# Past keys' logits earlier in the attention turn, with their moves split 7 and 9 over two queues

## The chip, the cores and the metric

One core of a Trainium2 chip runs the whole kernel. The metric is the device time in microseconds of one execution. The kernel before took 1530.39 us (median of three runs, 1528.37 to 1536.22).

## The reference

One inference step of a two-layer decoder, all in float32: an HGRN2 layer, then a stick-breaking attention layer, each followed by an MLP with squared ReLU. 512 prompt tokens and 8 sequences of 8 new tokens (64 sample tokens) go through together. The change touches the attention of the sample tokens to the 512 past positions of their sequence, whose keys and values lie in 4 pages of 128 rows:

```python
def stick_breaking(q, k, v, bias, q_offset):
    z = jnp.einsum('bqhd,bkhd->bhqk', q, k) * (HD_B ** -0.5)
    z = z + bias[None, :, None, None]
    mask = jnp.arange(Lk)[None, :] < (q_offset + jnp.arange(Lq))[:, None]
    u = jnp.where(mask, jax.nn.log_sigmoid(-z), 0.0)
    rev_excl = lax.cumsum(u, axis=3, reverse=True) - u
    A = jnp.where(mask, jnp.exp(jax.nn.log_sigmoid(z) + rev_excl), 0.0)
    return jnp.einsum('bhqk,bkhd->bqhd', A, v)
...
kv = rmsnorm(h, g_kv) @ w_kv          # new keys and values, also outputs
past_k = cache_k[page_table].reshape(Bs, -1, H_B, HD_B)   # 8 x 512 x 16 x 64
past_v = cache_v[page_table].reshape(Bs, -1, H_B, HD_B)
k_all = jnp.concatenate([past_k, k_new], axis=1)
q = (rmsnorm(h, g_mix[l]) @ w_q_b[j]).reshape(B, L, H_B, HD_B)
o = stick_breaking_blocked(q, k_all, v_all, sb_bias[j], past_len)
h = h + o.reshape(B, L, D_MODEL) @ w_out_b[j]
```

## The kernel before

Every product of the dense layers is made of three float32r matmuls (high by high, high by low, low by high), over 576 columns of tokens in two halves of 288. The five engines and the DMA queues of SP and POOL run programs written out by hand. Each executes in its own order and waits on semaphores by count; nothing reorders them.

Between the query projection and the output projection lie eight **turns**, `pair(j, ...)`, j = 0 to 7, on each engine. Turn j does two things side by side.

For the prompt, it handles head pair j: `keys_transposed`, `logits(j, g)` for three groups of query blocks, masks and reverse products on DVE (`mask`, `products`, `weights`), sigmoids on ACT (`gates`), the transposes of the weights (`weights_transposed`), and `weighted`. `new_rows`, `new_sums` and `new_values` are the attention of the sample tokens among themselves. `kv_fill(j + 1, k0, k1)`, inside a turn `fill(k0, k1)`, is the projection of the next pair's keys (parts 0 to 7) and values (8 to 15) into one accumulator, `acc[0]`. DVE frees it with `kv_copy(j + 1, 0)` (kf) and `kv_copy(j + 1, 1)` (vf). The weights come in one unit at a time: SP loads `kv_weights`, ACT makes the high part (`kv_split`), POOL the low part (`kv_low`), and SP may load the next unit only then.

For the samples, it handles one sequence s = j + 1 with all its heads. SP loads key pages (`key_page`, two buffers in Kp, 512 KB each). DVE transposes 32 by 32 blocks of a page into KX (`keys_turned(s, g)`, L2488). Sixteen DMAs of 64 KB each then move blocks between partitions, from KX to KT (`keys_moved(s, h)`, eight on SP, L540, and eight on POOL, L767), one such set for pages 0 and 1 (h = 0) and one for pages 2 and 3 (h = 1). KX and KT are single. So a set may be issued only when its pages are turned and the set before has been used by TensorE (zS_full). The transposes of the next two pages may run only once the moves have landed. `past_logits(s, h)` (L3339) are 16 matmuls on KT and on QB, the block of queries; they also need `fin_free`, the last copy out of the bank they write. After both halves ACT takes sigmoids (`past_gates`), DVE the reverse product and weights (`past_products`, `past_weights`), TensorE transposes them and multiplies them by the value pages Vp (`past_values`, L3355), DVE picks even and odd heads (`past_out_even`, `past_out_odd`, into Oc), and TensorE transposes Oc in the next turn (`past_finish`).

SP's program per turn is `pages_and_weights`: two key pages, `kv_store` (rows of keys and values, and two small stores of the sample rows), the second set of moves, four value pages, a weight unit, key page 2, the first set of moves of the next sequence, key page 3, a weight unit. The first sequence's pages are loaded and turned ahead of the turns. Its first set of moves waits for `unit_done`, the end of the query projection, as KT then lay over the operand xa of that projection.

## Time and profile before

| what | value |
|---|---|
| profiled execution | 1530.15 us, span 1528.1 us |
| mean granted TensorE clock | 0.982 |
| TensorE (PE) busy | 1447.9 us, 95% |
| VectorE (DVE) busy | 1142.5 us, 75% |
| ScalarE (ACT) busy | 765.0 us, 50% |
| GpSimd (POOL) busy | 383.5 us, 25% |
| DMA | 222.63 MB, mean 146 GB/s |
| PE busy, slices 18 to 26 of 40 | tenths 9 9 7 7 7 8 8 7 8 |

A slice is 38.2 us. The attention turns lie at 819 to 1110 us from the start of the span. "Granted clock" is the share of full speed that TensorE's throttle allowed. In a timeline a row is a run of equal instructions; the wait before it stands in brackets with what ended it. Rows of SP and of POOL's DMA are the time to issue a transfer, not to move its data.

### The profile page before, as it was taken

The page shows a single profiled execution, that of the slowest core. Times are in us where ns is not written, and L with a number is a line of the kernel's source. Part 1 is how long each engine was busy: PE and PEld are TensorE (multiplying, and loading weights), DVE is VectorE, ACT ScalarE, POOL GpSimd, SP SyncE. Part 2 cuts the span into 40 slices and gives each one's busy share as a digit, 9 for nine tenths or more (in the row PEclk, how much of TensorE's full clock was granted, in tenths as well). Part 3 has the DMA queues.
Part 4 walks back from the last instruction along what each step waited for, and adds up shares of the span by engine and source line. Part 5 has one row for each costly group of instructions (what it writes and reads, how often), then busy time and mean ns, then how long its engine had stood idle before and what let it go on. Part 6 is the DMA issues. An engine that isn't in the chain of part 4 may idle for free.

```text
span 1528.1 us, 32623 instructions
## 1 busy us (share of the span) xinstructions
PE 1447.9 (95%) x12792; PEld 1372.4 (90%) x12792; DVE 1142.5 (75%) x1847; ACT 765.0 (50%) x1168; POOL 383.5 (25%) x435
## 2 busy tenths in 40 slices
PE   8999999999999999999997788788899999999998
PEld 7999999989999999999995666667699999999998
DVE  8866666659998989889734566667669989899753
ACT  6444444436654646455512444445556546364543
POOL 3000000003223232322233343343142323223221
PEclk9999999999999999999997899999999999999999
DMA  6133333224777777777256777776236776778721
GB/s 188 56 86 86 86 85 86 86 86 103 160 175 155 181 152 156 179 161 164 89 159 185 214 229 230 220 225 214 76 104 147 164 180 151 163 170 173 159 83 63
DMA packets 247958, 222.63 MB, mean 146 GB/s; under 512 B 12364, under 2 KB 228500, under 8 KB 247828
## 3 DMA queue, kind: packets, MB, share of 16 engines
q1 hardware_dynamic: 157490, 155.74, 33.0%
q0 software_dynamic: 72256, 55.59, 21.7%
q10 hardware_dynamic: 18082, 9.48, 2.3%
q8 instruction: 92, 1.51, 0.4%
q14 instruction: 38, 0.31, 0.1%
HBM read 192.19 MB, written 11.80 MB: 133 GB/s over the span
## 4 chain that ended last, share of the span: by engine, by line
PE 80%; DVE 6%; SPq 4%; DMA 3%; issue 3%; ACT 2%; POOL 0%; DVEq 0%; ACTq 0%
PE acc L2823 21%; PE acc L3147 18%; PE pL L3147 12%; PE pMO L3147 12%; PE acc L3247 3%; SPq L540 3%; DMA KT<-KX 2%; PE pL L2944 1%; PE acc L3084 1%; DVE pg L2581 1%; PE pMO L3318 1%; PE acc L3355 1%; DVE KX L2488 1%; PE acc L3339 1%; PE pMO L3013 1%
## 5 line engine op out<-in xcount | busy, mean ns | idle before, releaser
L673 POOL TENSOR_TENSOR wlo<-wraw,whi 128x512 fp32r<-128x512 f32 x40 | 56.1, 1432 | 453.1 <-ACT whi L804 453.1
L2823 PE MATMUL acc<-xa_hi,whi 128*128 128x288 f32 x544 | 124.9, 311 | 0.6 <-issue 0.6
L890 ACT ACTIVATE hi<-wraw 128x1024 fp32r<-128x1024 f32 x60 | 63.7, 1062 | 107.2 <-DVE wraw L2005 106.9
L2823 PE MATMUL acc<-xa_hi,wlo 128*128 128x288 f32 x544 | 116.2, 295 | 0.0
L2823 PE MATMUL acc<-xa_lo,whi 128*128 128x288 f32 x544 | 115.8, 294 | 0.0
L873 ACT ACTIVATE hi<-wraw 128x1024 fp32r<-128x1024 f32 x60 | 63.7, 1061 | 101.8 <-PE acc L3147 101.5
L3147 PE MATMUL acc<-X_hi,hi 128*128 128x288 f32 x384 | 113.3, 295 | 0.7 <-DVE lo L2026 0.7
L3147 PE MATMUL acc<-X_lo,hi 128*128 128x288 f32 x384 | 113.4, 295 | 0.0
L3147 PE MATMUL acc<-X_hi,lo 128*128 128x288 f32 x384 | 113.3, 295 | 0.0
L2020 DVE TENSOR_TENSOR lo<-wraw,hi 128x1024 fp32r<-128x1024 f32 x60 | 73.3, 1222 | 40.0 <-ACT hi L873 40.0
L3147 PE MATMUL acc<-H_hi,hi 128*128 128x288 f32 x336 | 99.4, 296 | 1.3 <-DVE lo L2026 1.3
L3147 PE MATMUL acc<-H_lo,hi 128*128 128x288 f32 x336 | 99.2, 295 | 0.0
L3147 PE MATMUL acc<-H_hi,lo 128*128 128x288 f32 x336 | 99.2, 295 | 0.0
L2823 PEld LDWEIGHTS acc<-xa_hi,whi 128*128 128x128 f32 x544 | 85.5, 189 | 7.7 <-issue 5.3
L767 POOL DMA_DIRECT2D KT<-KX x128 | 63.0, 500 | 97.8 <-DVE KX L2488 63.3
L2823 PEld LDWEIGHTS acc<-xa_hi,wlo 128*128 128x128 f32 x544 | 87.1, 188 | 0.0
L2823 PEld LDWEIGHTS acc<-xa_lo,whi 128*128 128x128 f32 x544 | 86.9, 188 | 0.0
L739 POOL DMA_DIRECT2D wraw<-in_w_up_dram x32 | 40.7, 1272 | 152.6 <-DMA wraw<-in_w_up_dram 152.6
L3147 PE MATMUL pL<-X_hi,hi 128*128 128x288 f32 x256 | 76.0, 297 | 1.2 <-DVE lo L2030 1.1
L2026 DVE TENSOR_TENSOR lo<-wraw,hi 128x1024 fp32r<-128x1024 f32 x60 | 73.2, 1221 | 5.1 <-ACT hi L890 4.5
L3147 PE MATMUL pMO<-X_lo,hi 128*128 128x288 f32 x256 | 75.7, 296 | 0.0
L3147 PE MATMUL pL<-X_lo,hi 128*128 128x288 f32 x256 | 75.7, 296 | 0.0
(512 smaller groups left out, 4970.3 us busy)
## 6 DMA issues: line engine op xcount, KB each, us to landing
wraw<-in_w_up_dram SPq DMA_DIRECT2D x64, 512.0 KB, 6.6
wraw<-in_w_down_dram SPq DMA_DIRECT2D x64, 512.0 KB, 5.7
Kp<-in_cache_k_dram SPq DMA_DIRECT2D x32, 512.0 KB, 5.6
Vp<-in_cache_v_dram SPq DMA_DIRECT2D x32, 512.0 KB, 4.8
wraw<-in_w_in_a_dram SPq DMA_DIRECT2D x30, 512.0 KB, 5.0
wraw<-in_w_up_dram POOLq DMA_DIRECT2D x32, 256.0 KB, 4.8
S_even<-in_w_up_dram POOLq DMA_DIRECT2D x32, 256.0 KB, 6.9
S_odd<-in_w_up_dram POOLq DMA_DIRECT2D x32, 256.0 KB, 7.1
```

The source lines that it names most:

```text
L540: sp.dma_start(KT[32 * b:32 * b + 32, a], KX[32 * a:32 * a + 32, b]).then_inc(k_moved, 16)
L673: ins = pool.tensor_tensor(wlo[s][:, k:k + 2, :], wraw[s][:, k:k + 2, :], whi[s][:, k:k + 2, :].bitcast(F32), ALU.subtract)
L739: pool.dma_start(by_rows(G % 2)[:, 1, 0], w[:, 1, 1], accum_op=ALU.add).then_inc(row_sum, 16)
L767: pool.dma_start(KT[32 * b:32 * b + 32, a], KX[32 * a:32 * a + 32, b]).then_inc(k_moved_2, 16)
L873: act.activation(blocks4(hi02), by_rows(G % 2)[:, 0], ACT.Copy).then_inc(piece_hi, 1)
L890: act.activation(blocks4(hi31), by_depth(G % 2)[:, 0], ACT.Copy).then_inc(piece_hi, 1)
L2020: dve.tensor_tensor(blocks4(lo02), by_rows(G % 2)[:, 0], blocks4(hi02).bitcast(F32), ALU.subtract).then_inc(piece_lo, 1)
L2026: dve.tensor_tensor(blocks4(lo31), by_depth(G % 2)[:, 0], blocks4(hi31).bitcast(F32), ALU.subtract).then_inc(piece_lo, 1)
L2488: dve.transpose(KX[:, :, :, g % 2, :].rearrange("p b j k -> p j b k"), Kp[:, g % 2, :].rearrange("p (j b k) -> p j b k", b=4, k=32)).then_ ...
L2823: last = pe.matmul(acc[a][:, hf, 0:HALF], w[s][:, k, a * P:(a + 1) * P], x[k][:, hf * HALF:(hf + 1) * HALF], start=(k == 0 and n == 0), st ...
L3147: last = pe.matmul(out, w[i][:, k, :], x[:, k, slot, :], start=(k == 0 and m == 0 and i in (0, 1, 2, 4)), stop=(k == 3 and m == 2), skip_g ...
L3247: last = pe.matmul(acc[0][:, hf, 0:HALF], w[:, k, a * P:(a + 1) * P], x[:, k, hf * HALF:(hf + 1) * HALF], start=(k == 0 and m == 0), stop= ...
```

## The change

Nothing is computed differently. In each turn but the first, the first half of the next sequence's past logits comes right behind the first two parts of the fill. The second half comes behind `new_values`, no longer ahead of it, and the parts of the fill are cut in other places. On SP the second set of moves comes after the store of the key rows and ahead of the stores of value and sample rows. The sixteen moves of a set are dealt seven to SP and nine to POOL. DVE makes `k_low` and `q_low` ahead of `queries`, and turns key pages 2 and 3 ahead of `past_out_even`. In the arenas KT changes places with fg and pg, so that the first set of moves no longer waits for the query projection; all four pages of the first sequence are turned during it. In the first turn some steps change places too.

```diff
@@ -176,19 +176,20 @@
...
-        (kf, vf, khi, klo, qhi, qlo, kr, vr, sg, fg, pg, At1, KX) = arena(
+        (kf, vf, khi, klo, qhi, qlo, kr, vr, sg, At1, KT, KX) = arena(
...
-                 ("sg", [P, 2, 1280], F32), ("fg", [P, 2, 512], F32), ("pg", [P, 2, 512], F32), ("At1", [P, 512], F32),
+                 ("sg", [P, 2, 1280], F32), ("At1", [P, 512], F32), ("KT", [P, 4, NPAIR, 2, 32], F32),
...
-        (KT, sgS, fS, pS, ATp, pastO, newE, newO, QB, Oc, kvn, sN, fN, pN, dN, AN, qnew, At0) = arena(
-            xa_at, [("KT", [P, 4, NPAIR, 2, 32], F32), ("sgS", [P, 512], F32), ("fS", [P, 512], F32), ("pS", [P, 513], F32),
+        (fg, pg, sgS, fS, pS, ATp, pastO, newE, newO, QB, Oc, kvn, sN, fN, pN, dN, AN, qnew, At0) = arena(
+            xa_at, [("fg", [P, 2, 512], F32), ("pg", [P, 2, 512], F32), ("sgS", [P, 512], F32), ("fS", [P, 512], F32), ("pS", [P, 513], F32),
...
-        N_MOVE = 16 * 8
+        MOVES = [(a, b) for a in range(4) for b in range(4)]
+        SP_MOVES, POOL_MOVES = MOVES[:7], MOVES[7:]
@@ -535,9 +536,8 @@
...
                 wait(sp, zS_full, 2 * s + h)
-                for a in range(2):
-                    for b in range(4):
-                        sp.dma_start(KT[32 * b:32 * b + 32, a], KX[32 * a:32 * a + 32, b]).then_inc(k_moved, 16)
+                for a, b in SP_MOVES:
+                    sp.dma_start(KT[32 * b:32 * b + 32, a], KX[32 * a:32 * a + 32, b]).then_inc(k_moved, 16)
@@ -547,9 +547,11 @@
...
-            def kv_store(j):
+            def key_store(j):
                 sp.wait_ge(kr_done, j + 1)
                 sp.dma_start(k_out[:, :, bass.ds(j * P, P)], kr[:]).then_inc(kv_stored, 16)
+
+            def value_store(j):
                 sp.wait_ge(vr_done, j + 1)
@@ -569,8 +571,9 @@
...
                     key_page(j + 2, 1)
-                kv_store(j)
+                key_store(j)
                 keys_moved(j + 1, 1)
+                value_store(j)
                 value_pages(j + 1)
@@ -589,16 +592,16 @@
...
             key_page(0, 1)
+            key_page(0, 2)
+            key_page(0, 3)
+            keys_moved(0, 0)
             for a in range(2):
                 kv_weights(1, a)
-            key_page(0, 2)
-            key_page(0, 3)
-            sp.wait_ge(unit_done, U_OB)
-            keys_moved(0, 0)
-            value_pages(0)
-            keys_moved(0, 1)
             key_page(1, 0)
             key_page(1, 1)
+            sp.wait_ge(unit_done, U_OB)
+            keys_moved(0, 1)
+            value_pages(0)
             keys_moved(1, 0)
@@ -611,7 +614,8 @@
...
             panel(1, U_OB // 2 + 1, columns(1, lambda q: w_ob_v[:, 4 * q:4 * q + 4, :], 256))
-            kv_store(NPAIR - 1)
+            key_store(NPAIR - 1)
+            value_store(NPAIR - 1)
             for s in range(2):
@@ -762,14 +766,12 @@
...
                 wait(pool, zS_full, 2 * s + h)
-                for a in range(2, 4):
-                    for b in range(4):
-                        pool.dma_start(KT[32 * b:32 * b + 32, a], KX[32 * a:32 * a + 32, b]).then_inc(k_moved_2, 16)
+                for a, b in POOL_MOVES:
+                    pool.dma_start(KT[32 * b:32 * b + 32, a], KX[32 * a:32 * a + 32, b]).then_inc(k_moved_2, 16)
             kv_low(0, 0)
+            keys_moved(0, 0)
             kv_low(0, 1)
-            pool.wait_ge(unit_done, U_OB)
-            keys_moved(0, 0)
             keys_moved(0, 1)
@@ -2483,16 +2485,16 @@
...
                 if g % 2 == 0:
-                    wait(dve, k_moved, N_MOVE * (2 * s + g // 2))
-                    wait(dve, k_moved_2, N_MOVE * (2 * s + g // 2))
+                    wait(dve, k_moved, 16 * len(SP_MOVES) * (2 * s + g // 2))
+                    wait(dve, k_moved_2, 16 * len(POOL_MOVES) * (2 * s + g // 2))
                 dve.transpose(KX[:, :, :, g % 2, :].rearrange("p b j k -> p j b k"),
...
             for m in range(NB):
-                if m == NB - 2:
-                    keys_turned(0, 0)
-                    keys_turned(0, 1)
+                if m >= NB - 2:
+                    for g in range(2):
+                        keys_turned(0, 2 * (m - NB + 2) + g)
                 dve.wait_ge(unit_done, U_Q + m + 1)
@@ -2618,9 +2620,6 @@
...
             def pair(j, first, more):
-                if first:
-                    k_low(0)
-                    q_low(0)
                 mask(j, 0)
@@ -2655,15 +2654,14 @@
...
                 past_weights(j + 1)
+                k_low(j + 1)
+                q_low(j + 1)
                 if more:
                     queries(j + 2)
-                k_low(j + 1)
-                q_low(j + 1)
+                    keys_turned(j + 2, 2)
+                    keys_turned(j + 2, 3)
                 past_out_even(j + 1)
                 past_out_odd(j + 1)
-                if more:
-                    keys_turned(j + 2, 2)
-                    keys_turned(j + 2, 3)
                 kv_copy(j + 1, 1)
@@ -2722,16 +2720,16 @@
...
             queries(0)
-            keys_turned(0, 2)
-            keys_turned(0, 3)
             kv_copy(0, 0)
+            keys_turned(1, 0)
+            keys_turned(1, 1)
+            k_low(0)
+            q_low(0)
             dve.wait_ge(row_chain, 3)
...
             kv_copy(0, 1)
-            keys_turned(1, 0)
-            keys_turned(1, 1)
             pair(0, True, True)
@@ -3330,8 +3328,8 @@
...
             def past_logits(s, h2):
-                pe.wait_ge(k_moved, N_MOVE * (2 * s + h2 + 1))
-                pe.wait_ge(k_moved_2, N_MOVE * (2 * s + h2 + 1))
+                pe.wait_ge(k_moved, 16 * len(SP_MOVES) * (2 * s + h2 + 1))
+                pe.wait_ge(k_moved_2, 16 * len(POOL_MOVES) * (2 * s + h2 + 1))
                 pe.wait_ge(QB_ready, 4 * s + 4)
@@ -3372,40 +3370,37 @@
                 else:
                     past_finish(j)
                 fill(0, 2)
+                if not first:
+                    past_logits(j + 1, 0)
+                new_rows(j)
+                values_transposed(j)
                 if first:
                     past_values(0)
-                new_rows(j)
-                values_transposed(j)
-                fill(2, 3)
                 logits(j, 1)
+                fill(2, 4)
                 if first:
-                    fill(3, 4)
                     past_finish(0)
-                else:
-                    past_logits(j + 1, 0)
-                    fill(3, 4)
                 fill(4, 5)
-                if first:
-                    past_logits(1, 0)
                 weights_transposed(j, 0)
                 weights_transposed(j, 1)
                 new_sums(j)
                 logits(j, 2)
+                if first:
+                    past_logits(1, 0)
                 fill(5, 8)
+                new_values(j)
                 past_logits(j + 1, 1)
-                new_values(j)
                 weights_transposed(j, 2)
                 fill(8, 9)
                 weights_transposed(j, 3)
-                fill(9, 10)
+                fill(9, 12)
                 weights_transposed(j, 4)
-                fill(10, 11)
+                fill(12, 13)
                 weighted(j)
-                fill(11, 12)
                 past_transposed(j + 1)
-                fill(12, 14)
+                fill(13, 15)
                 past_values(j + 1)
-                fill(14, 16)
+                fill(15, 16)
             def ob_prompt_part(u, k):
@@ -3473,11 +3468,11 @@
...
             pe.wait_ge(acc_free[1], U_OB // 2 + 1)
-            kv_fill(0, 2, 8)
+            kv_fill(0, 2, 4)
             past_logits(0, 0)
-            kv_fill(0, 8, 13)
+            kv_fill(0, 4, 12)
             past_logits(0, 1)
-            kv_fill(0, 13, 16)
+            kv_fill(0, 12, 16)
             pair(0, True)
...
                 pair(j, False)
```

## Rows read from the trace of the kernel before

**Rows 1.** Windows of the attention: us, each engine's busy us (instructions), granted clock, DMA share, GB/s.
```profile
792.34:819.31 26.97, 19.15 (x130) 16.76 (x129) 8.32 (x21) 3.98 (x7) 10.46 (x18) 0.81 0.66 197
819.31:868.26 48.95, 35.64 (x304) 28.73 (x303) 27.26 (x49) 17.75 (x35) 17.96 (x28) 0.83 0.72 216
868.26:1048.44 180.18, 147.62 (x1333) 122.36 (x1331) 114.90 (x211) 86.39 (x170) 66.46 (x100) 0.93 0.73 221
1048.44:1078.84 30.40, 27.62 (x269) 23.23 (x268) 20.75 (x36) 17.03 (x34) 9.62 (x12) 1.00 0.45 142
```

**Rows 2.** Waits of TensorE, 792 to 1079: total us, times, longest.
```profile
PE acc L3339 <- DMA KT<-KX: 34.2, 9, 7.2
```

**Rows 3.** Timeline, TensorE, one usual turn: start, us, line, count, wait before it.
```profile
906.98 0.51 PE L3247 MATMUL acc<-xb_hi,whi 128*128 128x288 f32 x2 [0.70 <-DVE vf L2523]
...
911.35 1.07 PE L3339 MATMUL acc<-KT,QB 128*32 128x256 f32 x16
...
922.96 1.93 PE L3339 MATMUL acc<-KT,QB 128*32 128x256 f32 x16 [4.42 <-DMA KT<-KX]
...
930.48 0.66 PE L3305 MATMUL pMO<-ident,sg 128*128 128x128 f32 x4 [1.15 <-DVE sg L2589]
```

**Rows 4.** Timeline, the queue SP, the same turn and the next.
```profile
911.56 0.51 SPq L554 DMA_DIRECT2D out_dram<-vr  x1
...
914.09 5.26 SPq L540 DMA_DIRECT2D KT<-KX  x8
...
920.14 3.68 SPq L547 DMA_DIRECT2D Vp<-in_cache_v_dram  x4
...
934.70 0.34 SPq L531 DMA_DIRECT2D Kp<-in_cache_k_dram  x1
...
947.38 0.43 SPq L552 DMA_DIRECT2D out_dram<-kr  x1
```

**Rows 5.** Timeline, POOL, DVE and ACT, the same turn.
```profile
913.01 3.93 POOL L767 DMA_DIRECT2D KT<-KX  x8 [4.57 <-PE acc L3339]
...
920.14 2.91 POOL L753 TENSOR_TENSOR wlo<-wraw,whi 128x512 fp32r<-128x512 f32 x2 [3.20 <-ACT whi L1365]
...
926.26 2.37 DVE L2488 STREAM_TRANSPOSE KX<-Kp 128x1024 f32<-128x1024 f32 x2
...
939.28 0.35 DVE L2604 TENSOR_SCALAR Oc<-acc,even_odd 128x128 f32<-128x128 f32 x1 [5.09 <-PE acc L3355]
...
919.00 1.06 ACT L1365 ACTIVATE whi<-wraw 128x1024 fp32r<-128x1024 f32 x1
```

**Rows 6.** Timeline, TensorE, the seventh turn.
```profile
1063.21 1.07 PE L3339 MATMUL acc<-KT,QB 128*32 128x256 f32 x16 [0.77 <-DMA KT<-KX]
```

**Rows 7.** Timeline, TensorE, before and in the first turn.
```profile
802.20 0.85 PE L3247 MATMUL acc<-xb_hi,whi 128*128 128x288 f32 x2 [2.03 <-DVE kf L2523]
...
813.25 1.94 PE L3339 MATMUL acc<-KT,QB 128*32 128x256 f32 x16 [5.42 <-DMA KT<-KX]
...
850.48 1.93 PE L3339 MATMUL acc<-KT,QB 128*32 128x256 f32 x16 [7.22 <-DMA KT<-KX]
```

**Rows 8.** Timeline, SP and DVE, before the first turn.
```profile
802.93 5.26 SPq L540 DMA_DIRECT2D KT<-KX  x8
...
780.73 2.36 DVE L2488 STREAM_TRANSPOSE KX<-Kp 128x1024 f32<-128x1024 f32 x2
```

**Rows 9.** Operations of Kp and KT, 904 to 980; windows of the same turn.
```profile
DMA to landing us min/median/max: 3.7/5.7/6.1
...
L767 POOL DMA_DIRECT2D KT<-KX x32: 496/496/506, 913.0 to 968.3; - x32
...
904.53:909.50 4.97, 4.27 (x34) 3.53 (x33) 4.46 (x7) 3.93 (x6) 2.52 (x2) 1.00 0.00 0
...
909.50:938.00 28.50, 22.92 (x209) 19.23 (x211) 17.06 (x34) 13.33 (x29) 10.77 (x18) 0.88 0.93 278
...
938.00:940.83 2.83, 2.83 (x37) 2.16 (x30) 1.44 (x3) 0.00 (x0) 0.00 (x0) 1.00 0.00 1
```

## The prediction

> **What bounds the kernel now.** The profile was read in this order: the page's busy shares, where TensorE leads nearly everywhere; its forty slices, where the only low stretch of TensorE and of its clock is the middle, the attention; the waits of TensorE there; then the timelines of one turn, engine by engine. The reader should see first, in the table by stage, that the eight turns are not alike: 26.97 us lie ahead of the first, the first takes 48.95, the next five 180.18 together (36.04 each), the seventh 30.40 [rows 1]. The granted clock is 0.81 to 0.93 in the first three stretches and 1.00 in the seventh turn, which fetches no further key pages. So the bound is a wait, and the waits' table names it: past logits (L3339) stood 34.2 us for moved keys (KT<-KX) [rows 2]. In a usual turn (start T = 904.53, keys_transposed) the second past logits stand 4.42 us and then run at 1.93 us where the first half ran at 1.07; at 930.48 TensorE stands 1.15 for DVE's weights, at 906.98 0.70 for the copy of v [rows 3]. The queue rows say why the keys are late: first half logits only at T+6.8, then SP spends 911.56 to 914.09 on three stores before its eight moves (5.26 us), and the keys land 3.6 us after the last issue (919.35 to 922.96) [rows 3, 4].
>
> **The change, a usual turn.** Let v be the time after T at which DVE's copy of v frees the accumulator; before it is 2.2 (TensorE resumes at T+2.45).
> (1) Past logits of the first half now come right after fill(0, 2), 1.6 us behind v+0.25, so they start at v+1.9. Issuing engines follow 1.66 us after such a start (911.35 to 913.01) [rows 3, 5]: v+3.5. SP must also have issued the last weights, two pages and the key store, which it ended at T+7.0 (947.38+0.43, turn start 940.83) [rows 4].
> (2) Seven moves at 0.66 (5.26/8) are 4.6 us; nine on POOL at 0.50 are 4.5 [rows 4, 9]. With v near 4 the moves run T+7.5 to T+12.1 and land at T+15.7, against T+18.4 before.
> (3) On TensorE the past logits delay new_rows by 1.0 us; some of that is slack of DVE and ACT, and I add 0.35 to the end of the new copies on ACT (before 919.00, that is v+12.25) [rows 5]: v+12.6. new_values, now ahead of the second past logits, waits for it, 0.3 us, so these start at v+12.9 = T+17, after the keys. The key wait is gone; what is late next is the sample chain over ACT, a wait of about 0.6.
> (4) From second past logits to the turn's end the seventh turn took 15.63 (1063.21 to 1078.84, full clock) [rows 6]. Off go new_values, 0.3, and a wait for DVE's weights like the 1.15 of [rows 3], since three fills now precede it and DVE no longer stands 5 us before its transposes (2.37 at 926.26 [rows 5]): 14.0. Turn = v+26.9. With the old v of 2.2 that would be 29.1.
> (5) What sets v is the edit on DVE: the transposes of pages 2 and 3 move ahead of Oc and the copy of v. They wait for the first half's moves and for page 3. SP's route there: ACT's high weights from v+12.6, 1.06; POOL's low half 2.91; SP's weights, page 2 and moves: v+18.2 to v+22.8; page 3 at v+23.6 (0.8 after, as 934.70) [rows 4, 5]. The three stores and four value pages (2.5 + 0.8 + 3.68 [rows 4]) lie beside ACT and POOL: SP is done with them at about v+15.3, before 16.6. If that cover went, each us on SP is a us on v. Page 3 landed within 3.3 us before (engines idle from 938.00 [rows 9]); pages in general took 3.7 to 6.1, median 5.7. That gives v+26.9 to v+29.3. A transpose of 1.2, Oc's two operations 0.75 (939.28 [rows 5]) and the copy 0.7 follow: the next v is 2.7 to 5.1 and the turn 29.6 to 32.0.
> (6) The DMA engines give a second sum: 28.50 us at 0.93 in a turn, none before T+5 [rows 9]. If that lasts as long as now it ends at T+33.5, with 2.65 of DVE behind it; 26.9+v = turn and turn+v = 36.15 give 31.5. I take **31.0**, near both, v = 4.1: 5 x 31.0 against 180.18 is **-25.2**.
> (7) v = 4.1 makes a new wait of TensorE, T+1.5 to T+4.3. In the trace a wait of 2.03 was followed by pairs of 0.85 [rows 7], against 0.42 to 0.53 at full clock, waits of 0.70 and 1.15 were not. So it may bring a slow stretch in place of the one after 922.96. It costs nothing to 2.4 us a turn (2.4 as the estimate: the 1.93 of the past logits there stand against 1.07, and I double and add a half for the transposes and the fill behind them); the DMA engines run on meanwhile, so I take half a us, inside the 31.0.
>
> **Here a rule speaks against the change.** POOL's 32 issues took 496/496/506 ns, with DVE scanning and transposing beside them [rows 9]. The Trainium skill, "SBUF — State Buffer", its trap in which DVE blocks DMA, says that GpSimd can't write descriptors while DVE holds their shared port in a two-port mode, and such a DMA then waits until DVE's operation ends. By that rule nine moves on POOL are worse than eight, by up to one transpose of 1.2 us each time. In this trace no issue is stretched; going by it, I add nothing; by the rule a turn would be 31 to 32.
>
> **The start.** Pages 2 and 3 of the first sequence follow the transposes of 780.73 to 783.09 [rows 8]; moves (0,0) run 783.7 to 788.3 during the query units, since KT has left the query's operands and the wait for unit_done is gone; landed by 791. DVE turns pages 2 and 3 (2.4 us) until about 792.9, when the last query unit has just ended; its multiply and the query copies behind it end about a us later than now, beside kv_fill(0, 0, 4), which has TensorE until 795.5. The first past logits can't start before that fill's end and need not start later than now (they end at 802.20-2.03 = 800.17, so start at 799.1); I take 796.4, when the queries are in QB. Moves (0,1) follow 1.66 later, 798.1 to 802.7; SP has the value pages behind them now, not ahead. With the usual turn's 3.6 of landing they are there by about 805.3 to 806.3, and I take 805.3 since no 2 MB lie ahead (before: SP ended at 808.19, logits at 813.25 [rows 7, 8], 5.1 later). TensorE keeps a wait near 1 us for the copy of k in between. Second past logits 805.3, end 806.3, four fills at 0.8: the first turn starts at 809.5, not 819.31: **-9.8**. Bounds: -6 if the moves still take 5.1 to land and the clock stays low, -12 if not one wait remains.
> **The first turn.** DVE comes free about 2.5 us late for the copy of v (pages of the second sequence are turned first), ACT ends its gates at 816.2, the past store and two transposes hold dN until 824.0, so new_sums waits 2.6. Past logits of the next sequence then start at 825, moves 826.7 to 831.2, second ones at 834.3 instead of 850.48, still with a wait near 5 and a slow stretch behind [rows 7]. From there 16.6 (17.8 now, less 0.3 and a wait of 0.8): end at 850.9, length 41.4 against 48.95: **-7.5**, bounds -3 and -11.
> **Seventh turn.** v about 4 against 2.2 costs, new_values and the weights' wait give: 30.0 against 30.40, **-0.4** (-1.5 to +1.5). The last pair, both MLPs and the ends: nothing. The new places of fg, pg and KT change addresses alone; k_low and q_low ahead of the queries save or cost under 0.5 us beside TensorE's three fills: 0.
>
> **Sum.** -9.8 -7.5 -25.2 -0.4 = -42.9. The profiled execution took 1530.15 (span 1528.1), 0.24 under the median of 1530.39: 1487.2 against it, 1487.5 against the median.
>
> **Rivals.**
> A, *the DMA engines become the bound*: at 221 GB/s and 0.73 now [rows 1], a turn of 31 means 0.86. If work can't start before T+5 and each transfer is slower for the crowding, and TensorE restarts at half clock, turns are 33.5: 5 x 2.5 more, and 2 of the start lost: 1502. For it: 0.93 within the busy stretch; against: shares of 1.0 occur over 3 us stretches of it. Chance 0.22.
> B, *another wait takes the keys' place in full* (new_values for ACT, the last weights for DVE): turns 35, 5.2 off, start and first turn 10 off: 1515; with nothing gained there either, 1525, which is no change (half of this case). Against it stands the seventh turn, which has a key wait of 0.77 only [rows 6] and takes 30.40 at full clock. 0.06.
> C, *slower*: DVE stands in its queue. Transposes that wait for page 3 now stand ahead of the copy that frees the accumulator. A landing time L from issue gives a turn of about 30.1+(L-3.8). The start's 17.3 are eaten where the turn reaches 39.5, from L = 13.2; at L = 15 it is 41.3, +26.3 -17.7: 1539. Against: no page took over 6.1 [rows 9]. 0.05.
> D, the gain comes and more: v settles at 2.7, the start at its best bound, turns 29.3: 1475. 0.12.
> The forecast itself, turns of 30 to 32.5: 0.55.
>
> **Numbers.** 1487.5; range 1472 to 1508, which takes in A and D and leaves out B, C and their neighbours. What a measurement of this kernel can tell from no change is about 0.5%, 7.6 us: faster 0.92, same 0.03, slower 0.05.
>
> **What would show it.** Right: turns near 31 with a granted clock close to 1; first past logits near T+6, SP's seven moves from T+7.5, no wait of L3339 for KT<-KX in turns two to six; instead a wait of about 0.6 at L3330 for ACT newE and one of 2 to 3 us at the turn's start, on DVE's Oc or copy of v; the first turn from 809.5. Wrong: SP moves that start later than T+9 (store or weights wait for another engine), POOL issues over 0.6 us, page 3 landing over 6 us after its issue, or a clock of 0.9 and less in the usual turns.

## The result, and the profile after

The changed kernel takes **1517.47 us** (median of 4 runs, 1514.17 to 1521.05), against 1530.61 for the kernel before beside it: ratio 0.991, interval 0.9887 to 0.9932. That is 13 us faster, where 43 were forecast. The forecast of 1487.5 missed, and so did its range, which ended at 1508. The profiled execution took 1521.05 (span 1519.3), the slowest of the four.

By turn (start of keys_transposed to the next; the start counts from the first kv_fill, 792.34 before and 794.50 after, of which 1.2 us stood already where the query projection begins):

| stretch | before | forecast | after |
|---|---|---|---|
| start | 26.97 | -9.8 | 22.94 (-4.0) |
| first turn | 48.95 | -7.5 | 40.07 (-8.9) |
| five usual turns | 180.18 | -25.2 | 174.75 (-5.4) |
| seventh turn | 30.40 | -0.4 | 36.75 (+6.4) |

The windows of the kernel after answer to [rows 1] (us, busy times, clock, DMA share, GB/s): start (opened 0.1 us ahead of the first fill), first turn, and the five usual turns one by one.

```profile
794.40:817.44 23.04, 18.24 (x130) 15.47 (x130) 10.60 (x20) 3.88 (x7) 8.94 (x15) 0.85 0.68 193
...
817.44:857.51 40.07, 33.36 (x304) 27.43 (x303) 26.88 (x48) 17.54 (x35) 17.25 (x28) 0.91 0.93 266
857.51:893.20 35.69, 29.43 (x268) 24.52 (x267) 22.46 (x42) 17.06 (x34) 14.34 (x22) 0.95 0.80 232
893.20:929.71 36.51, 30.39 (x268) 24.70 (x267) 22.45 (x42) 17.06 (x34) 14.33 (x22) 0.91 0.76 227
929.71:963.57 33.86, 29.61 (x269) 23.98 (x268) 22.46 (x42) 17.06 (x34) 14.33 (x22) 0.95 0.78 235
963.57:998.23 34.66, 29.61 (x268) 24.27 (x267) 22.47 (x42) 17.06 (x34) 14.34 (x22) 0.95 0.76 230
998.23:1032.26 34.03, 29.62 (x268) 24.17 (x267) 22.45 (x42) 17.06 (x34) 11.86 (x17) 0.95 0.73 221
```

The usual turns are 33.86 to 36.51 long, not 31. The waits of TensorE show that the mechanism named in the forecast did come. The wait for moved keys in the usual turns, the row of [rows 2], is gone. What stands there instead is far larger than I had priced:

```profile
PE acc L3359 <- DVE Oc L2611: 22.3, 6, 5.6
PE pMO L3328 <- ACT newE L1422: 4.5, 7, 1.6
```

One usual turn of TensorE answers to [rows 3]. It is the longest of the five. T is 893.20; DVE frees the copy of v at 899.64, so v is 6.4, not 4.1:

```profile
893.20 0.60 PE L3256 MATMUL pMO<-ident,kf 128*128 128x128 f32 x4
...
899.03 0.47 PE L3359 MATMUL acc<-ident,Oc 128*128 128x128 f32 x1 [4.33 <-DVE Oc L2611]
...
899.88 0.82 PE L3245 MATMUL acc<-xb_hi,whi 128*128 128x288 f32 x2 [0.38 <-DVE vf L2525]
...
903.03 1.89 PE L3337 MATMUL acc<-KT,QB 128*32 128x256 f32 x16
...
914.69 0.49 PE L3328 MATMUL pMO<-AN,kvn 128*128 128x128 f32 x2 [0.49 <-ACT newE L1422]
...
915.11 1.07 PE L3337 MATMUL acc<-KT,QB 128*32 128x256 f32 x16
...
921.00 0.66 PE L3303 MATMUL pMO<-ident,sg 128*128 128x128 f32 x4 [0.63 <-DVE sg L2591]
...
929.71 0.60 PE L3256 MATMUL pMO<-ident,kf 128*128 128x128 f32 x4
```

Read from the top: TensorE does 1.5 us of work and stands until DVE's Oc at 899.03, and once more until v. The fill and the first past logits behind that wait take 3.15 and 1.89 where 1.6 and 1.07 are usual. The second past logits (915.11) follow new_values at once; no key wait. The stretch from v to them is 15.5 us, where 12.9 were forecast. From there to the end it is 14.6, where 14.0 were.

What DVE did meanwhile (answers to the 926.26 and 939.28 of [rows 5]):

```profile
895.76 2.37 DVE L2490 STREAM_TRANSPOSE KX<-Kp 128x1024 f32<-128x1024 f32 x2 [7.73 <-DMA KT<-KX]
...
898.62 0.35 DVE L2611 SCALAR_TENSOR_TENSOR Oc<-acc,even_odd,Oc 128x128 f32<-128x128 f32 x1
898.89 0.75 DVE L2525 TENSOR_TENSOR vf<-acc,rstd 128x576 f32<-128x576 f32 x1
...
930.28 2.37 DVE L2490 STREAM_TRANSPOSE KX<-Kp 128x1024 f32<-128x1024 f32 x2 [5.72 <-DMA KT<-KX]
```

DVE stood **7.73 us** in front of the transposes of pages 2 and 3, and what ended it was the landing of moved keys (KT<-KX), not page 3. Oc and the copy of v were queued behind it. The queue SP of the same turn answers to [rows 4]; the first set of moves goes out at 920.38:

```profile
905.03 4.33 SPq L540 DMA_DIRECT2D KT<-KX  x7
...
912.25 3.68 SPq L547 DMA_DIRECT2D Vp<-in_cache_v_dram  x4
918.81 0.40 SPq L527 DMA_DIRECT2D wraw<-in_w_kv_dram  x1
919.95 0.33 SPq L532 DMA_DIRECT2D Kp<-in_cache_k_dram  x1
920.38 4.51 SPq L540 DMA_DIRECT2D KT<-KX  x7
```

The last of those moves was out at 924.89, and DVE could go on at 930.28, 5.4 us later. The times from issue to landing say it for each set of this turn, first the second set (905 on), then the first one (920 on):

```profile
DMA to landing us min/median/max: 1.9/2.3/2.9
...
DMA to landing us min/median/max: 4.5/5.9/6.3
```

So the second set, with nothing issued on SP for 5 us ahead of it, lands in 2.3 us. The first set, with a weight unit and a key page (1 MB together) issued 1.6 and 0.4 us ahead, takes 5.9. The nine moves on POOL, whose own queue had nothing but moves, are as late (4.5/5.8/6.3). So the order within one queue isn't what delays a move; the traces point to what the DMA engines have in hand when it is issued, on either queue. In the usual turns of the kernel before the weight unit went out 3.7 to 4.8 us ahead of the first set, and that set landed in 3.9 to 4.6 (medians). In the turn of [rows 3] (the queue SP, and both queues' time to landing):

```profile
923.87 0.43 SPq L526 DMA_DIRECT2D wraw<-in_w_kv_dram  x1
...
DMA to landing us min/median/max: 3.5/4.0/4.6
```

### The profile page after: what moved, and what is told of

Its sections match the earlier page's. It is cut to its first block, busy times and chain, and to the rows that moved or that the text cites. A ratio compares the mean times of both kernels' runs of the same rounds, so it can differ in the third digit from the quotient of the medians.

```text
span 1519.3 us, 32621 instructions
## 1 busy us (share of the span) xinstructions
PE 1452.0 (96%) x12792; PEld 1374.2 (90%) x12792; DVE 1143.2 (75%) x1847; ACT 763.9 (50%) x1168; POOL 391.8 (26%) x451
## 4 chain that ended last, share of the span: by engine, by line
PE 77%; DVE 8%; DMA 4%; issue 4%; ACT 3%; SPq 3%; POOL 1%; DVEq 0%; ACTq 0%
PE acc L2821 21%; PE acc L3145 17%; PE pMO L3145 12%; PE pL L3145 12%; DMA KT<-KX 3%; PE acc L3245 3%; SPq L540 2%; PE pL L2942 1%; DVE pg L2583 1%; DVE KX L2490 1%; DMA wraw<-in_w_up_dram 1%; PE acc L3082 1%; PE acc L3337 1%; PE pMO L3011 1%; PE acc L3502 1%
## 5 line engine op out<-in xcount | busy, mean ns | idle before, releaser
L770 POOL DMA_DIRECT2D KT<-KX x144 | 71.0, 501 | 84.4 <-PE acc L3337 66.3
L2490 DVE STREAM_TRANSPOSE KX<-Kp 128x1024 f32<-128x1024 f32 x32 | 37.9, 1224 | 55.5 <-DMA KT<-KX 55.3
```

Source lines behind the costliest of these rows:

```text
L770: pool.dma_start(KT[32 * b:32 * b + 32, a], KX[32 * a:32 * a + 32, b]).then_inc(k_moved_2, 16)
L2490: dve.transpose(KX[:, :, :, g % 2, :].rearrange("p b j k -> p j b k"), Kp[:, g % 2, :].rearrange("p (j b k) -> p j b k", b=4, k=32)).then_ ...
```

## The experiments

Fifteen kernels were run, four times each (c2 and d3 ten times). Theory Q in the expectations below stands for the reading given here (DVE's place in its queue), theory D for the DMA engines as the bound. Each ratio is to the kernel before, timed beside it:

| kernel | median, us | ratio to before | interval |
|---|---|---|---|
| changed kernel | 1517.5 | 0.9910 | 0.9887 to 0.9932 |
| a1: transposes 2, 3 behind the copy of v | 1500.5 | 0.9813 | 0.9792 to 0.9834 |
| a2: the same, in the next turn behind the first products | 1506.3 | 0.9833 | 0.9797 to 0.9869 |
| a3: value pages at the turn's end | 1515.7 | 0.9906 | 0.9874 to 0.9937 |
| a4: transposes 2, 3 in the old place | 1508.3 | 0.9862 | 0.9839 to 0.9886 |
| b1: first set of moves first on SP | 1515.9 | 0.9915 | 0.9893 to 0.9938 |
| b2: first sequence's transposes late | 1516.1 | 0.9916 | 0.9899 to 0.9932 |
| b3: a1, b1 and b2 | 1499.4 | 0.9808 | 0.9789 to 0.9827 |
| b4: moves 8 and 8 | 1517.8 | 0.9919 | 0.9900 to 0.9938 |
| c1: TensorE's old order | 1519.7 | 0.9931 | 0.9912 to 0.9950 |
| c2: the old start | 1525.8 | 0.9972 | 0.9959 to 0.9984 |
| c3: stores ahead of the moves | 1518.1 | 0.9931 | 0.9906 to 0.9957 |
| c4: transposes next turn, SP reordered | 1508.7 | 0.9854 | 0.9829 to 0.9878 |
| d1: a1 and c1 | 1512.9 | 0.9887 | 0.9866 to 0.9908 |
| d2: transposes 2, 3 behind the past store | 1494.1 | 0.9760 | 0.9742 to 0.9778 |
| d3: kernel before, transposes behind the copy of v | 1529.3 | 0.9994 | 0.9981 to 1.0006 |

**a1, where DVE stands.**

```diff
                 if more:
                     queries(j + 2)
-                    keys_turned(j + 2, 2)
-                    keys_turned(j + 2, 3)
                 past_out_even(j + 1)
                 past_out_odd(j + 1)
                 kv_copy(j + 1, 1)
+                if more:
+                    keys_turned(j + 2, 2)
+                    keys_turned(j + 2, 3)
```

> The changed kernel with one edit: DVE turns key pages 2 and 3 behind the copy of v, not ahead of Oc. Theory Q (the transposes stand in DVE's queue for the first set of moves, whose data lie behind 3 MB of other transfers, and hold Oc and the copy of v): TensorE's wait on DVE Oc (22.3 us in 6 turns) goes, v falls from 6.4 to about 2.2; part comes back, since the next mask now stands behind the same transposes until about T+3 to T+5. Turns of 32 to 34 instead of 34 to 36.5, the seventh near 33: 1500 to 1510. Theory D (the DMA engines carry no more than they do, 230 GB/s at a share of 0.78): turns stay at 34 to 36, 1515 to 1520, the wait comes out elsewhere.

1500.5: two lines on DVE are worth 17 us. The five usual turns take 158.39, 31.7 each, and the same bytes move at 253 GB/s. That rules out the idea that the DMA engines carry no more (my rival A, theory D). The mask behind the transposes now holds up the past store instead. Waits of TensorE and the window of the five turns:

```profile
PE acc L3338 <- DVE pastO L2618: 12.9, 6, 3.9
...
856.58:1014.97 158.39, 141.88 (x1332) 118.44 (x1331) 112.64 (x211) 85.42 (x170) 69.14 (x105) 0.98 0.84 253
```

**a2 and a4, other places.** a2 puts `keys_turned(j + 1, 2)` and `(j + 1, 3)` of turns two on behind `products(j, 0, 0)`. a4 puts the pair back between `past_out_odd` and the last `kv_copy`.

> The changed kernel with pages 2 and 3 turned only in the next turn, behind the first products, where DVE stood 3.6 us anyway. Theory Q: neither Oc, v nor the first mask waits for the moves; new rows and the second products come about 1 us later than without the transposes; turns of 30 to 32: 1490 to 1500. Theory D: turns of 34 to 36, 1515 to 1520, with a TensorE wait for moved keys (L3337) back.

> The changed kernel with pages 2 and 3 turned in the old place, behind Oc and ahead of the copy of v. Theory Q: Oc comes in time, but the copy of v still stands behind the landing, so v is the same less the 0.75 of Oc; TensorE's wait moves from Oc (L3359) to the copy of v (L3245). Turn 0 to 0.7 us shorter: 1513 to 1517, no change that can be measured. If the forward move of the two transposes had cost the gain by itself, this would give 1500 or less.

a2 gave 1506.3, within 1498 to 1509 from run to run, slower than expected: SP's next pages and the second set of moves wait for these transposes, and DVE's products stand behind them. TensorE stood 10.8 us in all for DVE's weights there. a4 gave 1508.3, 9 us better than the changed kernel, where I had expected 0 to 4. So of the change's parts this one, the transposes ahead of Oc, made it slower: without it the change wins about 22 us, not 13. DVE stood 9.7 us for moved keys instead of 44.1, since it waits for Oc's input first. TensorE's waits for Oc and the copy of v at the head of the turns were 25.1 us together in the changed kernel (22.3 and 2.8) and are 17.5 here, all for the copy; that is most of the 9 us. Why they fell by more than Oc's own 0.75 us a turn is not settled.

**a3, fewer bytes ahead of the first set.**

```diff
                 value_store(j)
-                value_pages(j + 1)
+                if j == 0:
+                    value_pages(j + 1)
...
                     key_page(j + 2, 3)
+                if j < NPAIR - 2:
+                    value_pages(j + 2)
                 if weights:
```

> The changed kernel with DVE's order untouched; SP issues the four value pages of the next turn at the end of a turn, when the DMA engines stand empty, not between the two sets of moves. Theory Q: 2 MB fewer lie ahead of the first set of moves, it lands 4 to 4.5 us after issue instead of 5.9, and is issued earlier by up to the 3.7 us of the value pages where SP was the last; DVE's wait falls from 5.7..9 to 2..4 and turns are 31 to 33: 1495 to 1505. Theory D in its form 'the same bytes take the same time whatever the order' still gains the empty stretch, turns of 33 to 34: 1508 to 1514. If the landing of the moves is set by their own form (16 small transfers between partitions) and not by what lies ahead, nothing changes: 1517.

No change, 1515.7. The set of this turn landed in 5.2 us (median) instead of 5.9. SP in one turn, and DVE's wait behind it:

```profile
914.88 0.39 SPq L527 DMA_DIRECT2D wraw<-in_w_kv_dram  x1
916.02 0.36 SPq L532 DMA_DIRECT2D Kp<-in_cache_k_dram  x1
916.49 4.38 SPq L540 DMA_DIRECT2D KT<-KX  x7
...
926.05 2.37 DVE L2493 STREAM_TRANSPOSE KX<-Kp 128x1024 f32<-128x1024 f32 x2 [5.43 <-DMA KT<-KX]
```

The DMA engines were empty until the weight unit at 914.88 (it waits for POOL's low half). Then 1 MB and the moves went out within 6 us, and DVE got its keys at 926.05. So the 2 MB that had been issued 4.5 to 8 us ahead of the set hardly matter. What is issued just ahead was left in place here, and the issue itself waited for POOL; b1 tests that.

**b1, the moves ahead of that megabyte.**

```diff
                 value_pages(j + 1)
+                if more_pages:
+                    keys_moved(j + 2, 0)
                 if weights:
                     weights(0)
                 if more_pages:
                     key_page(j + 2, 2)
-                    keys_moved(j + 2, 0)
                     key_page(j + 2, 3)
```

> The changed kernel with one edit on SP: the first set of moves of the next sequence is issued ahead of the weight unit and key page 2, not behind them. Theory Q2 (what holds the first set is the megabyte of weights and key page issued 1.5 us ahead of it on the same queue, and the wait for POOL's low half in front of that; the value pages further ahead don't matter, as moving them away changed nothing): the set is issued about 3 us earlier and lands 2 to 3 us after its last issue instead of 5.4, so DVE's wait of 44.1 us in 6 turns falls under 10, Oc comes in time, turns are 30 to 32 and the seventh near 31: 1490 to 1498. Theory M (sixteen moves between partitions beside other transfers take 5 to 6 us in any order): issue 3 us earlier only, turns 32 to 33.5: 1500 to 1508. Theory D (total bytes): 1515.

Half right, and the time is the same, 1515.9. The moves do land in 2.6 us instead of 5.9, on both queues, though the value pages went out 3.4 to 7 us ahead of them: it was the megabyte just ahead that made them late. But DVE's wait has a new name, since the pages it needs as well are issued later:

```profile
916.17 4.38 SPq L540 DMA_DIRECT2D KT<-KX  x7
920.59 0.59 SPq L527 DMA_DIRECT2D wraw<-in_w_kv_dram  x1
922.25 1.79 SPq L532 DMA_DIRECT2D Kp<-in_cache_k_dram  x2
...
DMA to landing us min/median/max: 2.0/2.6/3.0
...
927.22 2.37 DVE L2491 STREAM_TRANSPOSE KX<-Kp 128x1024 f32<-128x1024 f32 x2 [5.67 <-DMA Kp<-in_cache_k_dram]
```

So the wait has two gates, the set of moves and the pages. Against the start of the next turn the moves ended it at +0.6 us in the changed kernel (930.28 against 929.71), the pages end it at +0.5 in b1 (927.22 against 926.72). Easing one finds the other. Taking work from behind the wait (a1) eases both.

**b2, the start.** `keys_turned(0, 2)` and `(0, 3)` go behind `queries(0)`; the early moves stay.

> The changed kernel with pages 2 and 3 of the first sequence turned behind the query copies, as before the change, not ahead of the last query unit's multiply; the early first set of moves stays. Theory Q: the multiply and the query copies come 4 to 5 us sooner, TensorE's wait of 4.0 us for DVE qT and the slow stretch behind it go, the first turn starts 3 to 5 us sooner: 1512 to 1514. Rival: the second past logits still wait for a set of moves that needs pages 2 and 3 turned (landed at 797 at the earliest), so only 0 to 1 us is won: 1516 to 1517.

1516.1: the rival was right. TensorE's wait moves to the second past logits (4.1 us).

**b3, all three** (a1, b1, b2 together).

> The changed kernel with three edits: the first set of moves first on SP, pages 2 and 3 turned behind the copy of v, and behind the query copies at the start. Theory Q2: the key path leaves TensorE's way; the turns reach the floor of the seventh turn before, 28.5 to 30.5, 5 x 5 us under the changed kernel, the seventh 30, the start -4: 1480 to 1488. Theory D: the DMA engines' 26.5 us of work a turn and their empty stretch set 33 or more: 1500.

1499.4, no better than a1, where 11 to 19 less were expected. With the transposes behind the copy of v the landing is mostly out of the way already, and b1 and b2 have little left to ease: TensorE's wait for the past store is 10.1 us instead of 12.9.

**b4 and c3, the split and the stores.** b4 has `MOVES[:8], MOVES[8:]`; c3 has `value_store(j)` ahead of `keys_moved(j + 1, 1)`.

> The changed kernel with the moves split 8 and 8 again. By my sum a move more on SP is 0.66 us later issue of the first set on SP, where POOL ends 0.5 sooner; the first set is late, so each turn pays 0 to 0.7: 1517 to 1522, nothing that can be measured. If POOL's moves are the slow ones (descriptors written by software beside DVE): 8 and 8 is faster, 1508 to 1514.

> The changed kernel with the three stores (value rows, two of sample rows) ahead of the second set of moves again. SP's seven moves start 2.5 us later in each turn and land at about T+17 to T+18, where the second past logits stand ready at T+21: hidden, since v of 6.4 has put them late. The value pages and what follows on SP keep their time. No change that can be measured, 1516 to 1519. If the moves' landing were the bound: 5 x 2.5, 1530.

1517.8 and 1518.1. Neither part of the change does anything that can be measured, as long as v puts the second past logits after the second set anyway. Whether they matter where DVE doesn't hold v (a1, d2) was not tested. Nor are POOL's moves the slow ones.

The sameness of b4 hides two things that the profiles show, one execution each. With 8 and 8 the five usual turns take 178.5 us, 3.8 longer than in the changed kernel, and the seventh takes 33.28, 3.5 shorter. Part of what makes the seventh long with nine moves is a pause of POOL in the middle of the set that this turn waits for:

```profile
1021.99 1.07 POOL L770 DMA_DIRECT2D KT<-KX  x2 [0.67 <-DVE KX L2490]
1031.34 3.43 POOL L770 DMA_DIRECT2D KT<-KX  x7 [8.27 <-issue]
```

The second row begins with the 129th move that POOL issues. In all fourteen kernels with nine moves on POOL the pause stands at this move, 3.5 to 8.9 us long; the kernel before, d3 and b4 issue 128 in all and have none. What POOL waits for there the profile doesn't name, and no run settles it.

**c1 and c2, the other two parts undone.** c1 takes TensorE's `pair` from the kernel before. c2 takes the start from it (SP's and POOL's order, DVE's places of four pages' transposes and of `k_low(0)` and `q_low(0)`, the fills cut 8, 5, 3).

> The changed kernel with TensorE's order of a turn as before the change: first past logits behind logits(j, 1), second ones ahead of new_values, the old cuts of the fill. Everything else stays (split, stores behind the moves, early start, DVE's new order). Theory: the earlier first past logits are what takes the key wait away; without them the second past logits wait again, 1 to 3 us (SP's moves start at T+9 instead of T+8), and DVE's transposes still hold Oc and v: turns of 36 to 38, 1525 to 1535. Rival: the gain of the change came from SP's order and the start alone, TensorE's order gave nothing: 1517.

> The changed kernel with the start as before: first set of moves after the query projection, pages 2 and 3 turned after the query copies, the second sequence's first pages after the copy of v, fills cut 8, 5, 3. The turns are as changed. The trace gives 4 us to the start and 9 to the first turn; of the 9 most is TensorE's order within the turn and some the earlier pages of the second sequence. So 4 to 8 us slower: 1521 to 1525. Rival: the start gives nothing since the set was late both ways: 1517.

c1: 1519.7, only 2 us slower, less than I expected and within the spread of the runs (1514 to 1521 for the changed kernel). The key wait is back (19.3 us in seven turns), but the wait on Oc has shrunk to 6.3 us, as the turn is late anyway.

c2: 1525.8, 8 us slower, just above what I expected. So undoing the start takes away 8 of the 13 us that the change won. That is no share of a sum: a4, c1 and d1 show that the parts don't add up.

**c4, five edits**: the transposes as in a2, the first set of moves ahead of weights and key page 2 (b1), the next sequence's first two key pages behind the second set of moves on SP, and b2.

> The changed kernel with its transposes of pages 2 and 3 in the next turn behind the first products, SP issuing the first set of moves ahead of weights and key page 2, and the first two key pages of the sequence after next behind the second set of moves, plus the start's turned pages behind the query copies. No DVE transposes then wait for a landing ahead of Oc, v or the first mask. Theory Q: turns of 30 to 31.5: 1490 to 1497, under the 1499 of three edits. Rival: the transposes of 2.4 us stand ahead of the second set of moves instead, so the second past logits and the products are late by as much: 1500 to 1506.

1508.7, on the rival's side and a little above its range. TensorE stood 16.2 us for DVE's weights, behind the transposes of 2.4 us that now precede the second products and the second set of moves. What each of the edits does by itself this run can't tell.

**d1, d3 and d2.** d1 joins a1 and c1. d3 makes a1's edit on the kernel before. d2:

```diff
                 if not first:
                     past_store(j)
+                    keys_turned(j + 1, 2)
+                    keys_turned(j + 1, 3)
                 products(j, 0, 0)
...
                     queries(j + 2)
-                    keys_turned(j + 2, 2)
-                    keys_turned(j + 2, 3)
```

> The changed kernel with DVE's transposes of pages 2 and 3 behind the copy of v (that alone gave 1500.5) and with TensorE's old order of a turn (that alone gave 1519.7). Theory Q: TensorE's early past logits are worth 3 us a turn where the transposes don't hold v, so this stands 12 to 20 above 1500.5: 1513 to 1520. Rival (TensorE's order is worth nothing in either case): 1500 to 1503.

> The kernel before with one edit: DVE turns pages 2 and 3 behind the copy of v. v is 0.7 us earlier and TensorE's 0.70 us at the turn's start go, but the second past logits wait for the keys as before, with the first mask 2.4 us later behind the transposes: 1526 to 1533, no change. If DVE's order were the sole cause of the 17 us, this would be near 1513.

> The changed kernel with pages 2 and 3 turned in the next turn right behind the past store, ahead of the first products. TensorE's wait for DVE pastO (12.9 us in the kernel with transposes behind the copy of v) goes, since mask and past store no longer stand behind the landing; the first products come 2.4 us later, of which ACT's first gate hides 0.5. Theory Q: 1496 to 1502. Rival (the products are on the path in full, 5 x 1.9 more): 1505 to 1510.

The table of two by two:

| | transposes ahead of Oc | behind the copy of v |
|---|---|---|
| TensorE's old order | 1519.7 | 1512.9 |
| TensorE's new order | 1517.5 | 1500.5 |

TensorE's new order is worth 12.4 us where DVE doesn't stand in its way, and where it does 2.2, which can't be told from nothing (the intervals of c1 and the changed kernel overlap). DVE's edit is worth 17.0 with TensorE's new order, 6.8 with the old one, and nothing on the kernel before (d3, 0.9994, as expected). Neither edit is "the" cause; each hides the other. d2 is the fastest, 1494.1, 23 us under the changed kernel and 2 under what I expected. Its five usual turns and their waits:

```profile
857.42:1012.55 155.13, 142.94 (x1332) 117.27 (x1331) 112.91 (x211) 85.41 (x170) 69.84 (x107) 0.99 0.86 255
...
DVE KX L2490 <- DMA KT<-KX: 2.1, 2, 1.0
```

They take 155.13 us, **31.0 each**, at a clock of 0.99 and 255 GB/s. DVE waits 2.1 us for landings in all five, where it waited 44.1 in six turns of the changed kernel. The moves themselves land no sooner: over the five turns their median is 6.1 us (at most 9.8), in the changed kernel 3.1 (at most 8.0). What counts is what stands in DVE's queue behind the landing, not the landing.

## Why the prediction was wrong

Two terms of the sum for a usual turn failed, v (step 5) and the slow stretch behind the new wait (step 7). The sum was v = 4.1, 12.9 from v to the second past logits, 14.0 from there to the turn's end. Read from the trace of the changed kernel, us:

| turn from | v | v to second past logits | to the end |
|---|---|---|---|
| forecast | 4.1 | 12.9 | 14.0 |
| 857.51 | 6.4 | 14.6 | 14.6 |
| 893.20 | 6.4 | 15.5 | 14.6 |
| 929.71 | 4.5 | 14.8 | 14.6 |
| 963.57 | 5.2 | 14.8 | 14.6 |
| 998.23 | 4.6 | 14.8 | 14.6 |

Over the five turns the forecast is 19.8 us short: 6.7 by v, 10.0 by the stretch behind it, 3.1 by the rest.

*What bounds the kernel, and step (1) to (4).* Right. The second past logits were bound by moved keys and are no longer; ACT newE stands in their place with 0.5 us (forecast 0.6). From them to the end it is 14.6 (14.0), since 0.6 us of the wait for DVE's weights stayed, which step (4) had taken off whole.

*Step (5), the first that failed.* It names the right mechanism (transposes ahead of Oc and v) and even the place, but prices the wrong landing. It says that the transposes wait for the first set and for page 3, and then has a term for page 3 alone: with 3.6 us after SP's last issue, as for the second set, the set was there at v+26.4, ahead of the page at v+26.9. The first set needed 5.4 in the turn shown, and 5.4 to 6.4 in the first four usual turns. That wasn't plain in the trace of before: its usual turns had this set in 3.9 to 4.6. But step (5) itself put the weight unit 1.6 us ahead of the moves, and in the one turn of before where it had been about as near, 2.5 us, the first, the set took 6.5 and DVE stood 0.50 us for it (the queue SP, the times to landing, and DVE):

```profile
856.06 5.53 SPq L540 DMA_DIRECT2D KT<-KX  x8
...
DMA to landing us min/median/max: 6.2/6.5/7.5
...
868.02 2.37 DVE L2488 STREAM_TRANSPOSE KX<-Kp 128x1024 f32<-128x1024 f32 x2 [0.50 <-DMA KT<-KX]
```

861.59 to 868.02 is 6.4 us. With 6.4 in place of 3.6 my own sum for step (5) gives the set at v+29.2, a transpose pair of 2.4, Oc and copy: v of 6.1. The measured v is 6.4 in the turn from 893.20, ahead of which the set took 6.4, and 4.5 to 5.2 in the three after it, where it took 5.4 to 5.9. I read the landing off the set that TensorE waited for, and didn't ask what lay ahead of the other.

*Step (7), the second, and the larger.* I gave the slow stretch a price of 0 to 2.4 us a turn and took 0.5, with no reason but that the DMA engines run on. From v to the second past logits the usual turns took 1.7 to 2.6 us more than forecast, 2.0 in the mean; in the turn shown 3.15+1.89 against 1.6+1.07 is 2.4 of it. The granted clock of this turn, by 3 us:

```profile
899.00:902.00 3.00, 2.60 (x10) 2.33 (x11) 2.49 (x5) 1.99 (x4) 0.00 (x0) 0.50 1.03 276
902.00:905.00 3.00, 3.00 (x22) 1.50 (x22) 0.05 (x1) 0.43 (x1) 0.00 (x0) 0.55 0.81 292
905.00:908.00 3.00, 3.00 (x28) 2.76 (x29) 2.38 (x5) 1.01 (x3) 2.49 (x6) 1.00 0.47 126
```

It fell to 0.50 after 4.3 us of standing and was back at 905. A late v isn't needed for that. In the turn from 929.71, where v was 4.5, near the forecast, TensorE stood 2.34 and 0.52 us, and past logits again took 1.94 instead of 1.07:

```profile
933.54 0.33 PE L3359 MATMUL acc<-ident,Oc 128*128 128x128 f32 x1 [2.34 <-DVE Oc L2611]
...
936.68 1.94 PE L3337 MATMUL acc<-KT,QB 128*32 128x256 f32 x16
```

So with every landing as forecast the usual turns would have been near 33, not 31. That figure is an estimate: 4.1, 12.9 and 2.0, 14.0. The 4.42 us wait of before and its slow stretch had only changed their place within the turn: off the second past logits, onto Oc.

Together: v 2.3 us too late, 2.6 of slow stretch and 0.6 behind the second past logits make 36.5 out of 31.0 in the turn from 893.20.

*Seventh turn.* Forecast -0.4, measured +6.4, outside its bounds. I carried v over as 4 and overlooked that this turn too inherits the transposes of the one before; DVE stood 9.0 us there and v was 7.7. Of that about 3 us (against the 4.6 of the turn before) go with POOL's pause of 8.27 us in this set, shown under b4, which nothing in the forecast had.

*Start.* Forecast -9.8, measured -4.0, outside its bounds of -6 and -12, by the same slip. The forecast lets this set land 2.7 us after its last issue, which none of its rows shows. Counted from the first fill, which lies 2.2 us later in this profile, the first set of moves went out as forecast, at 785.49, but with two key pages just ahead and two weight units behind. It landed at 797.15, 7.1 us after the last issue and 4 later than forecast. So the last query unit's multiply came at 799.44, TensorE stood 3.95, and the fills and past logits behind that ran slow (queue SP, DVE, TensorE):

```profile
785.49 4.55 SPq L540 DMA_DIRECT2D KT<-KX  x7
...
797.15 2.37 DVE L2490 STREAM_TRANSPOSE KX<-Kp 128x1024 f32<-128x1024 f32 x2 [8.08 <-DMA KT<-KX]
799.44 0.72 DVE L2499 TENSOR_TENSOR qT<-acc,rstd 128x576 f32<-128x576 f32 x1
...
800.21 0.85 PE L3245 MATMUL acc<-xb_hi,whi 128*128 128x288 f32 x2 [3.95 <-DVE qT L2499]
...
803.39 1.94 PE L3337 MATMUL acc<-KT,QB 128*32 128x256 f32 x16
```

*First turn.* Forecast -7.5, measured -8.9: right, and not only in the sum. From the turn's start the first past logits came at 15.4 us (forecast 15.5), the second at 24.8 (24.8), and the rest took 15.3 (16.6).

*The page on SBUF.* The prediction drew on the Trainium skill, "SBUF — State Buffer", section "SBUF: two separate sides" (the trap in which DVE blocks DMA), for a price of up to a transpose per set. That page of the Trainium skill speaks of operations of DVE in a two-port mode; no run here shows that the transposes are such. The trace has POOL's nine issues in 4.43 us with DVE at work beside them, and b4 shows no difference (1517.8 against 1517.5). The pause at the 129th move is another thing: DVE was busy in the first half of it and idle in the second.

*Rivals.* C was the mechanism that came, by the moves instead of page 3, and not strong enough to make the kernel slower. B had the numbers: another wait in the place of the keys', turns of 35 and 1515 us, where 34.95 and 1517.5 were measured. It named ACT and the weights for that wait, not Oc, had a chance of 0.06 and lay outside the range. A, the DMA engines as the bound, is refuted by a1 and d2 (253 and 255 GB/s, shares of 0.84 and 0.86); two of its conditions, transfers slowed by crowding and TensorE at half clock, did come. The forecast of 31.0 us a turn was reached by d2, whose transposes don't stand ahead of the copy. That it is the same number is in part luck: the sum behind it has a wait at the turn's head that d2 doesn't have.

## What to carry to other kernels

The time from issue to landing belongs to what else is under way when a transfer is issued, not to a kind of transfer, and a second queue doesn't escape it. Before an instruction is moved ahead of something critical, look for its wait in every turn of the trace, and at what is issued just ahead of the transfer it waits for (1.6 us here, against 3.7 to 4.8 before). Price the slow clock behind a new wait from the slow stretch behind the old one. When an in-order engine waits for a transfer with two gates, take the work out from behind the wait first; speeding one gate up only shows the other. And undo parts in pairs as well as singly: here one edit read 2 us alone and 12 us once the other was out of its way.

## What the runs showed of the hardware

Sixteen moves of 64 KB between partitions landed in 2.3 to 3.0 us (medians of the second sets of six turns) when SP had issued nothing for 2 us and more, and in 5.2 to 6.5 (first sets of four turns) with 1 MB issued 1.6 us ahead and less. In the turn shown the nine on POOL's queue were as late as the seven on SP's (medians 5.8 and 6.1).

The 129th move on POOL came 3.5 to 8.9 us late in each of fourteen kernels; three kernels with 128 moves had no such pause. The cause is open.

Waits of TensorE of 2.3 to 4.3 us were followed in each usual turn by a stretch that cost 1.7 to 2.6 us, in four of the five with a granted clock of 0.50 over 2 us and more.

In 8 us of the start the DMA engines showed a share of 1.05 to 1.16 at only 217 to 232 GB/s where moves and weight units were issued together. In 6 us of a turn of a3 they showed 1.01 and 1.04 at 333 and 403 GB/s, with moves issued as well. What makes the difference was not measured apart.
